# Splitting VectorE's mixing of mLSTM heads in two parts, one output unit's token tiles swapped, and rounding steps reordered

**Profiler page.** How to read it: one execution, slowest core, us unless ns; L and a number is a source line. 1 busy time by engine, 2 the same in 40 slices (tenths; PEclk the granted TensorE clock), 3 DMA queues, 4 the chain that set the end, 5 groups by cost and what they waited for, 6 DMA issues and landing times.

```text
span 1423.0 us, 18669 instructions
## 1 busy us (share of the span) xinstructions
PE 1388.8 (98%) x7233; PEld 1179.0 (83%) x7233; DVE 1149.8 (81%) x1448; ACT 888.6 (62%) x1099; POOL 52.7 (4%) x89
## 2 busy tenths in 40 slices
PE   8999999999999999999999999999999999999996
PEld 7998888887899877788888888888888888888875
DVE  6666756656776678798999998999999989989886
ACT  6344444434544444577777777777777777777763
POOL 2200300400000000010000000000000000000000
PEclk9999999999999999999999999999999999999998
DMA  9844795554543324699999999999999999999931
GB/s 353 263 159 156 232 318 178 179 196 158 178 147 103 107 76 155 241 342 404 377 355 371 357 349 384 356 360 367 365 358 370 357 375 354 357 370 359 365 132 45
DMA packets 142425, 392.20 MB, mean 276 GB/s; under 512 B 13216, under 2 KB 40288, under 8 KB 142080
## 3 DMA queue, kind: packets, MB, share of 16 engines
q1 hardware_dynamic: 138096, 377.01, 73.5%
q0 software_dynamic: 3504, 12.13, 2.6%
q10 hardware_dynamic: 736, 1.84, 0.4%
HBM read 383.60 MB, written 7.34 MB: 275 GB/s over the span
## 4 chain that ended last, share of the span: by engine, by line
PE 86%; DVE 10%; ACT 2%; issue 1%; DMA 0%; DVEq 0%; ACTq 0%
PE bank L1674 26%; PE bank L1675 26%; PE bank L1676 26%; DVE weights_lo L1053 4%; PE bank L2219 1%; PE bank L1994 1%; PE bank L2074 1%; ACT weights_hi L685 1%; PE bank L1981 1%; PE bank L1855 1%; PE bank L1984 1%; PE bank L2178 0%; PE bank L2179 0%; DVE hT_lo L1114 0%; PE bank L2245 0%
## 5 line engine op out<-in xcount | busy, mean ns | idle before, releaser
L1053 DVE TENSOR_TENSOR weights_lo<-raw_weights,weights_hi 128x1024 fp32r<-128x1024 f32 x708 | 827.9, 1224 | 89.6 <-ACT weights_hi L685 86.9
L685 ACT CAST weights_hi<-raw_weights 128x1024 fp32r<-128x1024 f32 x708 | 705.6, 1054 | 190.2 <-PE bank L1676 182.0
L1674 PE MATMUL bank<-weights_hi,gathered_hi 128*128 128x512 f32 (+1 forms) x784 | 290.1, 370 | 0.4 <-DVE weights_lo L1053 0.4
L1675 PE MATMUL bank<-weights_hi,gathered_lo 128*128 128x512 f32 (+1 forms) x784 | 288.9, 369 | 0.0
L1676 PE MATMUL bank<-weights_lo,gathered_hi 128*128 128x512 f32 (+1 forms) x784 | 288.4, 368 | 0.0
L1674 PEld LDWEIGHTS bank<-weights_hi,gathered_hi 128*128 128x128 f32 x784 | 147.6, 188 | 26.3 <-DVE weights_lo L1053 1.0
L1676 PEld LDWEIGHTS bank<-weights_lo,gathered_hi 128*128 128x128 f32 x784 | 147.4, 188 | 25.2
L1675 PEld LDWEIGHTS bank<-weights_hi,gathered_lo 128*128 128x128 f32 x784 | 147.6, 188 | 24.9
L1674 PE MATMUL bank<-weights_hi,expert_hiddenT_hi 128*128 128x512 f32 x352 | 141.1, 401 | 0.0
L1676 PE MATMUL bank<-weights_lo,expert_hiddenT_hi 128*128 128x512 f32 x352 | 139.1, 395 | 0.0
L1675 PE MATMUL bank<-weights_hi,expert_hiddenT_lo 128*128 128x512 f32 x352 | 139.1, 395 | 0.0
(11 more groups left out here) (316 smaller groups left out, 1578.5 us busy)
## 6 DMA issues: line engine op xcount, KB each, us to landing
raw_weights<-in_fe_w_down SPq DMA_DIRECT2D x176, 512.0 KB, 5.0
raw_weights<-in_fe_w_gate SPq DMA_DIRECT2D x128, 512.0 KB, 5.0
raw_weights<-in_fe_w_up SPq DMA_DIRECT2D x128, 512.0 KB, 4.8
raw_weights<-in_fe_w_gate SPq DMA_DIRECT2D x48, 384.0 KB, 4.0
raw_weights<-in_fe_w_up SPq DMA_DIRECT2D x48, 384.0 KB, 4.0
raw_weights<-in_ga_w_in SPq DMA_DIRECT2D x32, 512.0 KB, 10.6
raw_weights<-in_mb_w_in SPq DMA_DIRECT2D x32, 512.0 KB, 4.3
raw_weights<-in_fd_w_gate SPq DMA_DIRECT2D x22, 512.0 KB, 4.0
```

The lines of the kernel that those rows point to most:

```text
L685: a.copy(whi[:, u % HIS, half], raw[:, slot_of(u), half]).then_inc(hi_ready, 1)
L1053: d.tensor_tensor(wlo[:, slot_of(u), half], raw[:, slot_of(u), half], whi[:, u % HIS, half].bitcast(F32), ALU.subtract).then_inc(lo_ready, 1)
L1674: m.matmul(o, sh, mh, start=start, stop=False, **kw)
L1675: m.matmul(o, sl, mh, start=False, stop=False, **kw)
```

**Starting point.**

| What | Value |
|---|---|
| time, median of 3 runs | 1427.65 us (1424.92 to 1427.92) |
| profiled execution, its own time | 1424.72 us |
| its span | 1423.0 us |
| TensorE (PE) busy | 1388.8 us, 98% of the span |
| VectorE (DVE) busy | 1149.8 us, 81% |
| ScalarE (ACT) busy | 888.6 us, 62% |
| chain of work that ended last | PE 86%, DVE 10%, ACT 2% |
| HBM traffic | 275 GB/s over the span |

**Computes.**

```python
def mlstm_mixer(h, w_in, ...):
    xm, z = jnp.split(h @ w_in, 2, axis=-1)
    xc = jax.nn.silu(causal_conv(xm, conv_w, conv_b))
    ...
    hc = mlstm_chunkwise(heads(q), heads(k), heads(v), log_i, log_f)   # 8 heads of 256
    hc = hc - jnp.mean(hc, axis=-1, keepdims=True)
    hn = hc * lax.rsqrt(jnp.mean(hc * hc, axis=-1, keepdims=True) + EPS)
    hn = hn.reshape(B, S, MLSTM_INNER) * norm_g
    out = jax.nn.sigmoid(z) * (hn + skip * xc)
    return out @ w_out

def swiglu(h, w_gate, w_up, w_down):
    return (jax.nn.silu(h @ w_gate) * (h @ w_up)) @ w_down

def gmlp_mixer(h, w_in, ...):
    uv = jax.nn.gelu(h @ w_in, approximate=False)
    u, v = jnp.split(uv, 2, axis=-1)
    v = layer_norm(v, ln_g, ln_b)
    ...
```

**Modification.** Six places change. No arithmetic is added or removed.

- gMLP input: ScalarE rounds one unit more ahead of its first wait for `u_scaled`.
- Dense FFN: in the step `b == NB` both rounding engines do the last `down` unit ahead of the turned hidden block.
- mLSTM z: TensorE turns `a_tok` after one of four column groups of z's block (1, 1), where it did so after two.
- VectorE's `mix_out` becomes `mix_sum` (add, gate) and `mix_low` (low part), and other work comes between the two: the statistics of the last head, the unit of `mb_w_out` that was rounded first, the normalisation of heads 4 to 7, and from head 3 on the next unit. The unit rounded ahead of heads 0 and 1 is now behind head 1's sum, and `take_z(3)` is behind both.
- ScalarE takes head 2's high part ahead of rounding a unit.
- TensorE starts the first output unit with token tile 1 (banks 2 and 3), and waits for z's banks only ahead of tile 0.

```diff
--- before.py
+++ after.py
@@ -746,7 +746,7 @@
                 split_hi(U_GIN + 2 * i + 5)
             for i in range(4):
                 un = U_GIN + 8 + 2 * i + 2
-                split_hi(un + 2)
+                split_hi(un + (3 if i == 0 else 2))
                 for b in range(2):
                     act.wait_ge(u_scaled, 2 * i + b + 1)
                     uu = uT[:, 4 * i + 2 * b:4 * i + 2 * b + 2, :]
@@ -786,6 +786,8 @@
                         for t in range(NT):
                             a.activation(sg[:, t, :], ps[gu_bank(b) + t][:, 0:FB], ACT.Silu, scale=rstd[:, t:t + 1]).then_inc(silu_done, 1)
                         split_hi(un + 2)
+                    if b == NB:
+                        split_hi(base_unit + down_pos[b - 2] + 2)
                     if 1 <= b <= NB:
                         act.wait_ge(hid_turned, b)
                         a.copy(hidTh[:, (b - 1) % 2].rearrange("p j t -> p (j t)"), ps[2][:]).then_inc(hidT_hi, 1)
@@ -910,8 +912,8 @@
                 take_mixed(0)
                 gate_z(2)
                 take_mixed(1)
+                take_mixed(2)
                 split_hi(U_MOUT + 3)
-                take_mixed(2)
                 act.wait_ge(z_copied, 8)
                 for g in range(3, H):
                     gate_z(g)
@@ -1264,6 +1266,8 @@
                         d.scalar_tensor_tensor(out=hid[:, b % 2, t, :], in0=ps[gu_bank(b) + t][:, FB:2 * FB], scalar=rstd[:, t:t + 1],
                                                in1=sg[:, t, :], op0=ALU.mult, op1=ALU.mult).then_inc(hid_ready, 1)
                     split_lo(un + 2)
+                if b == NB:
+                    split_lo(U_FFN + down_pos[b - 2] + 2)
                 if 1 <= b <= NB:
                     dve.wait_ge(hidT_hi, b)
                     d.tensor_tensor(hidTl[:, (b - 1) % 2].rearrange("p j t -> p (j t)"), ps[2][:],
@@ -1430,7 +1434,7 @@
                                                   ALU.subtract, ALU.mult)
                         ins.then_inc(hn_ready, 1)
 
-                def mix_out(g):
+                def mix_sum(g):
 
                     dve.wait_ge(hn_turned, g + 1)
                     dve.wait_ge(skip_ready, 2 * g + 2)
@@ -1442,6 +1446,9 @@
                     link(ins)
                     dve.wait_ge(z_ready, g + 1)
                     d.tensor_tensor(otmp[:, g % 2], otmp[:, g % 2], sz(2 * g, 2), ALU.mult).then_inc(mixed_ready, 1)
+
+                def mix_low(g):
+
                     dve.wait_ge(mixed_hi, g + 1)
                     d.tensor_tensor(olo[:, 2 * g:2 * g + 2, :], otmp[:, g % 2], ohi[:, 2 * g:2 * g + 2, :].bitcast(F32),
                                     ALU.subtract).then_inc(mixed_lo, 1)
@@ -1458,17 +1465,21 @@
                         split_lo(U_MIN + 15 + h // 2)
                     if h == 5:
                         norm_heads(0)
+                mix_sum(0)
+                stats(H - 1)
+                mix_low(0)
+                mix_sum(1)
                 split_lo(U_MOUT + 2)
-                mix_out(0)
-                mix_out(1)
+                mix_low(1)
                 take_z(3)
-                mix_out(2)
+                mix_sum(2)
+                norm_heads(1)
+                mix_low(2)
                 split_lo(U_MOUT + 3)
-                stats(H - 1)
-                norm_heads(1)
                 for g in range(3, H):
+                    mix_sum(g)
                     split_lo(U_MOUT + g + 1)
-                    mix_out(g)
+                    mix_low(g)
                 embedding_lo(1)
                 add_to_x(0, 3, U_PROJ1, 0)
                 split_lo(U_PROJ1 + 1)
@@ -2033,12 +2044,12 @@
                 m.matmul(ps[7][:, 64:64 + H], tri_incl[:], logf[:, 0, :], start=True, stop=True)
                 m.matmul(ps[7][:, 64 + H:64 + 2 * H], ones[:], logf[:, 0, :], start=True, stop=False)
                 m.matmul(ps[7][:, 64 + H:64 + 2 * H], tri_incl[:], logf[:, 1, :], start=False, stop=True).then_inc(cums_mm, 1)
-                z_block(1, 1, range(0, 2))
+                z_block(1, 1, range(0, 1))
                 pe.wait_ge(a_ready, 1)
                 for t in range(NT):
                     ins = m.transpose(ps[7][0:H, 256 + t * P:256 + (t + 1) * P], a_tok[:, t, :], ident[:])
                 ins.then_inc(a_turned, 1)
-                z_block(1, 1, range(2, 4))
+                z_block(1, 1, range(1, 4))
                 pe.wait_ge(m_ready, 1)
                 for t in range(NT):
                     ins = m.transpose(ps[7][:, 96 + t * H:96 + (t + 1) * H], scan[0][:, P + t * P:P + (t + 1) * P], ident[0:H, 0:H])
@@ -2094,14 +2105,29 @@
                 for g in range(4):
                     turn_hn(g)
                 z_block(3, 1)
+
+                def rows_out_first(u):
+
+                    pe.wait_ge(lo_ready, 2 * u + 2)
+                    pe.wait_ge(num_copied, H)
+                    pe.wait_ge(qn_copied, H)
+                    for t in (1, 0):
+                        if t == 0:
+                            pe.wait_ge(z_copied, 8)
+                        for kk in range(2):
+                            for h in range(2):
+                                w0 = kk * D + h * CW
+                                ins = mm3(ps[2 * t + h][:], ohi[:, kk, t * P:(t + 1) * P], olo[:, kk, t * P:(t + 1) * P],
+                                          hi(u)[:, w0:w0 + CW], lo(u)[:, w0:w0 + CW], start=kk == 0, stop=False)
+                    ins.then_inc(unit_used, 1)
+
                 for g in range(H - 2):
                     pe.wait_ge(mixed_lo, g + 1)
                     if g == 0:
-                        pe.wait_ge(z_copied, 8)
-                        pe.wait_ge(num_copied, H)
-                        pe.wait_ge(qn_copied, H)
+                        rows_out_first(U_MOUT)
+                        continue
                     rows_out(U_MOUT + g, lambda kk, t: ohi[:, 2 * g + kk, t * P:(t + 1) * P],
-                             lambda kk, t: olo[:, 2 * g + kk, t * P:(t + 1) * P], 0, g == 0, False)
+                             lambda kk, t: olo[:, 2 * g + kk, t * P:(t + 1) * P], 0, False, False)
                     if 1 <= g < 5:
                         turn_hn(g + 3)
                     if g == 5:
```

**Effect.** The kernel needs nearly the same time, 0.3% less.

| | before | after |
|---|---|---|
| time, median of 10 runs each | 1427.63 us (1424.92 to 1429.47) | 1421.9 us (1419.86 to 1425.51) |
| span of the profiled execution | 1423.0 us | 1418.1 us |

The ratio of after to before is 0.997, with a 95% interval of 0.9959 to 0.9981: 4.3 us faster, between 2.7 and 5.9. The two medians lie 5.7 us apart; the ratio is taken over all runs. The ten executions of the changed kernel fall in two groups that go with their mean granted TensorE clock (six of 1419.9 to 1422.0 us at 0.990 to 0.994, four of 1425.1 to 1425.5 at 0.988 to 0.989), and that spread makes the interval wide for so small a difference.

What follows compares the result with a forecast made beforehand. The prediction took TensorE to bound the kernel, busy for 98% of the span. Its terms, 1.4 + 1.3 + 1.2 + 1.35 = 5.25 us saved, gave a forecast of 1422.4 us, range 1419.5 to 1426.0.

Steps and rivals of the forecast that it cites:

- The gMLP's input, counted as 1.40: In the gMLP's input, rounding a unit ahead of ScalarE's wait before the Gelu removes TensorE's wait of 1.40 us.
- The dense FFN, counted as 1.30: In the dense FFN, rounding the last unit ahead of the turned hidden block covers TensorE's gap of 1.30 us.
- z, counted as 1.2: In z's block, turning one column group sooner starts VectorE's scan about 1.4 us earlier, covering a 1.22 us gap; counted 1.2.
- The mixing, counted as 1.35: In the output, gaps of 2.41 and 0.67 us give less than their length: 0.7 at the start, 0.65 at the end.
- The experts themselves passed the gain on, as forecast: In the experts, bound by TensorE, the gain made ahead of them should be passed on.
- the prediction's way to a slower time: Third output unit's low part several microseconds late, experts losing other gains to weight waits: about 1431 us; chance of slower 0.03.

**Why the prediction came true, and where it fell short.**

**The main cause.** The changed kernel is faster because TensorE, which sets the time, waits less at four places. Its waits there came to 1.40 + 1.30 + 1.22 + 2.41 + 0.67 = 7.00 us and came down to 1.67; by the starts of the same instructions in the two traces the four places gave 1.69, 1.52, 1.29 and 1.43 us, together 5.93. The prediction named these waits and summed to 5.25. The time went from 1427.63 to 1421.9 us, ratio 0.997 (0.9959 to 0.9981); the forecast was 1422.4. Two runs bear the split out: with the three reorders alone (gMLP input, dense FFN, z) the kernel took 0.9973 of the time of before (0.9962 to 0.9983), with the mixing alone 0.9989 (0.998 to 0.9998).

**Part of the closeness is luck.** Two misses had opposite signs: in the profiled executions the four places were worth 5.93 us where 5.25 were counted, and TensorE's clock, which the sum leaves out, took 1.03 of it back. And the runs of the changed kernel alone spread over 5.7 us, more than the whole gain of 4.3 by the ratio, so that a median 0.5 us from the forecast says little by itself; the waits that went say more.

**The gMLP's input, counted as 1.40, worth 1.69.** ScalarE sat idle 13.02 us ahead of the Gelu with a unit's rounding queued behind it. Rounded ahead of that wait it ran at 68.23 us, in the idle time, VectorE had the low part before TensorE wanted it, and no wait is left. The Trainium skill, "TensorE: Matmul & The Clock Gate", section "Architectural detail: the array is 16× 32×32, not 1× 128×128", says that the queues of ScalarE and VectorE are strictly first in, first out; the trace agrees, since for 13.02 us nothing overtook the Gelu.

**The dense FFN, counted as 1.30, worth 1.52, and z, counted as 1.2, worth 1.29.** The last FFN unit was rounded at 329.69 and had its low part from 331.29 on, ahead of the turned hidden block; TensorE does not wait. The transposes of `a_tok` moved one column group forward: VectorE waited 1.36 us for them where it had waited 2.81, and the scan was done when TensorE came to it. The counts were short by up to 0.3 us, because more goes with a wait than TensorE's idle time: at the gMLP's input the first matmul behind the wait starts 1.53 us earlier than before (79.50 for 81.02) and the seventh 1.69 (80.38 for 82.07), since the first ones behind a wait start further apart than the ones after them.

**The mixing, counted as 1.35, worth 1.43.** The prediction said that tile 1 would start at once, that tile 0 would wait 1.3 us for `take_z(3)`, that the third unit's low part would arrive just about in time, and that the wait of 0.67 at the end would go. Measured: no wait, 1.37, 0.30, no wait. That the last wait is gone follows from VectorE's pace. Its timeline in the later heads, before, two heads' low parts:

```profile
562.23 0.69 DVE L1446 TENSOR_TENSOR mixed_lo<-out_tmp,mixed_hi 128x512 fp32r<-128x512 f32 x1 [0.69 <-ACT mixed_hi L905]
563.18 2.36 DVE L1053 TENSOR_TENSOR weights_lo<-raw_weights,weights_hi 128x1024 fp32r<-128x1024 f32 x2 [0.26 <-ACT weights_hi L685]
...
567.74 0.69 DVE L1446 TENSOR_TENSOR mixed_lo<-out_tmp,mixed_hi 128x512 fp32r<-128x512 f32 x1 [0.69 <-ACT mixed_hi L905]
```

And after:

```profile
556.60 0.69 DVE L1453 TENSOR_TENSOR mixed_lo<-out_tmp,mixed_hi 128x512 fp32r<-128x512 f32 x1
...
560.99 0.69 DVE L1453 TENSOR_TENSOR mixed_lo<-out_tmp,mixed_hi 128x512 fp32r<-128x512 f32 x1
```

A head took VectorE 5.51 us, in which it waited 0.69 for ScalarE's rounding of the head and 0.26 for that of the unit. With the unit's low part between the sum and the head's low part it takes 4.39, with no wait, and so it runs ahead of TensorE, which needs about 6.0 for a head: the last head's low part starts at 569.76 us where it started at 578.77.

**The parts of the mixing need each other.** The swap of TensorE's token tiles alone took away the whole wait of 2.41 us at the first unit and changed nothing in the time (ratio 0.9997): TensorE waited 1.52 + 0.41 + 0.89 us later, since VectorE still needed 5.51 us for a head. VectorE's new order without the swap made TensorE wait 4.22 us for z's last banks, and all of the change's gain was gone (ratio 1.0003), although the three reorders were still in. The wait is only a part of that loss: with 16 idle matmuls put into it the same order gave 0.9979 (0.997 to 0.9989), and the stretch from z's last block to the first residual add took 49.80 us, where it was 51.78 without the filling, 49.56 before and 48.13 with the whole change. So without the swap the mixing gains nothing, and behind the unfilled wait TensorE ran at its lower clock, which cost 1.31 us up to the residual add. The rest of the difference between these two ratios is not explained.

**The step that fell short: nothing was put down for the clock.** The prediction counted waits only, said that nothing is added to them, and so took what lies between them as fixed. It was not. In the profiled executions TensorE's granted clock took 0.81 us off the gain ahead of z's last block (six matmuls took 2.91 us where they had taken 1.54, behind the same wait of 1.82 us), gave 1.30 from the router to the experts' end (the slow matmuls, which had stood behind a wait of 1.07 us, now stood ahead of it and took its place), and took 1.52 at the turn after the experts (3.68 us where it had been 1.97). So the 5.93 us that the changes made came out as 4.9 in the span. The experts themselves passed the gain on, as forecast: it was 6.11 us at their first matmul and 6.42 at their end. The single executions point the same way: the mean granted clock was 0.988 to 0.994 in the ten of the changed kernel and 0.990 to 0.996 in the 61 of the kernel before that were run beside the experiments. That the prediction's way to a slower time, experts that stall for weights, did not come is seen in the waits: behind the start of the experts neither trace has a wait for a weight's low part longer than 0.4 us.

**What to carry to other kernels.**

List the waits of the engine that sets the time, one by one, and ask of each what the releasing engine did ahead of it: of the four places here two were a step that stood in program order behind a wait it did not need, and a third a step behind work that could come later; moving it was worth the whole wait. Where a chain passes between two engines and back (VectorE, ScalarE, VectorE), put other work of the first into the gap, and compare the period of the chain with that of the consumer before starting the consumer earlier: an earlier start alone gave nothing. Count a longer wait of TensorE as possibly more than its length, because the clock behind it may be lower: here 1.31 us behind one of 4.22.

**What the runs showed of the hardware that was not expected.**

- The granted clock was at one of two levels, 1.00 and 0.50 (2.4 and 1.2 GHz), in all windows but those in which it changed. A 128x512 matmul took 0.40 us at the one and 0.63 at the other, and successive ones started 0.23 and 0.43 us apart. The Trainium skill, "TensorE: Matmul & The Clock Gate", section "Part 1: The HAM clock gate (the "warmup" mystery)", says that the gate passes either half of the pulses or all of them and nothing between; these traces agree.
- The same wait of 1.82 us was followed by the full level in three profiles (before, the mixing alone, the swap alone) and by the lower one in five (2.91 us for the six matmuls in four: after, the reorders alone, and the runs without the swap with no filling and with 30 matmuls; 2.38 us with 16, where the level fell while they ran). It can't be told from the length of a wait alone. The five are the kernels that hold the three reorders and the three those that don't; with one profile of each, whether the reorders bring the lower level on is open.
- Behind a wait of 4.22 us the first unit ran at the lower level, and 16 idle matmuls (3.7 us) in that wait kept it at the full one, worth 1.31 us up to the first residual add behind the output. With 30 idle matmuls the unit ran at the full level too, but they ran 2.3 us past the wait.
